# Two of eight down projections, computed by halves of the tokens

**Trace summary.** One profiled execution on the slowest core, in us unless ns is written; L12 is line 12 of the kernel. 1 busy time (PEld: TensorE's weight loads), 2 busy tenths in 40 slices (PEclk: granted clock), 3 DMA queues, 4 the chain that ended last, 5 costly groups with the idle time before them and its releaser, 6 DMA issues.

```text
span 1972.8 us, 33924 instructions
## 1 busy us (share of the span) xinstructions
PE 1939.4 (98%) x14995; PEld 1804.8 (91%) x14995; DVE 1421.1 (72%) x1645; ACT 1044.6 (53%) x1250; POOL 100.6 (5%) x114
## 2 busy tenths in 40 slices
PE   7999999999999998999999999999999999999999
PEld 6999889999999995999999998799999999889998
DVE  7776677876787565777587658887758765778763
ACT  6554556654555444654365455665536544566542
POOL 3000001000200001100000000010000000001000
PEclk9999999999999998999999999999999999999999
DMA  7656534665665683565666554356566656445653
GB/s 231 187 185 185 163 129 135 204 192 177 209 194 184 194 246 85 185 194 186 202 189 196 189 189 129 108 171 192 182 203 192 192 184 184 147 128 172 193 192 106
DMA packets 336384, 350.45 MB, mean 178 GB/s; under 512 B 10077, under 2 KB 331886, under 8 KB 336238
## 3 DMA queue, kind: packets, MB, share of 16 engines
q1 hardware_dynamic: 331742, 343.58, 54.8%
q10 hardware_dynamic: 4496, 4.70, 1.2%
HBM read 346.04 MB, written 2.22 MB: 177 GB/s over the span
## 4 chain that ended last, share of the span: by engine, by line
PE 92%; DVE 3%; ACT 2%; DMA 2%; issue 1%; POOL 1%; ACTq 0%; SPq 0%; DVEq 0%; POOLq 0%
PE banks L1465 28%; PE banks L1449 21%; PE banks L1444 21%; PE banks L1435 5%; PE banks L1437 4%; PE banks L1436 4%; PE banks L1479 3%; PE banks L1696 1%; PE banks L1749 1%; DMA u_away<-sb_u_pad 1%; ACT sb_w_high L471 1%; PE banks L1716 1%; DVE sb_w_low L809 1%; PE banks L1733 1%; PE banks L1937 1%
## 5 line engine op out<-in xcount | busy, mean ns | idle before, releaser
L809 DVE TENSOR_TENSOR sb_w_low<-sb_raw,sb_w_high 128x2048 fp32r<-128x2048 f32 (+1 forms) x332 | 751.6, 2267 | 212.6 <-ACT sb_w_high L471 212.2
L471 ACT ACTIVATE sb_w_high<-sb_raw 128x2048 fp32r<-128x2048 f32 (+1 forms) x332 | 618.7, 1868 | 129.4 <-DMA sb_raw<-in_ffn_w_down 110.9
L1465 PEld LDWEIGHTS banks<-sb_x_both,sb_w_high 128*128 128x128 f32 x3180 | 409.5, 188 | 27.4
L1465 PE MATMUL banks<-sb_x_both,sb_w_high 128*128 128x256 f32 x3180 | 414.3, 276 | 0.0
L1444 PE MATMUL banks<-sb_x_both,sb_w_high 128*128 128x512 f32 x1226 | 355.4, 394 | 2.2 <-ACT sb_w_high L471 2.2
L1449 PE MATMUL banks<-sb_x_both,sb_w_low 128*128 128x256 f32 x2472 | 353.1, 277 | 0.0
L1449 PEld LDWEIGHTS banks<-sb_x_both,sb_w_low 128*128 128x128 f32 x2472 | 322.6, 188 | 8.9
L1465 PEld LDWEIGHTS banks<-sb_h_both,sb_w_high 128*128 128x128 f32 x1662 | 217.5, 188 | 16.5
L1465 PE MATMUL banks<-sb_h_both,sb_w_high 128*128 128x256 f32 x1662 | 220.3, 276 | 0.0
L1444 PEld LDWEIGHTS banks<-sb_x_both,sb_w_high 128*128 128x128 f32 x1226 | 200.0, 188 | 16.9 <-ACT sb_w_high L471 2.5
L1449 PE MATMUL banks<-sb_h_both,sb_w_low 128*128 128x256 f32 x1216 | 169.6, 276 | 0.0
(11 more groups left out here) (237 smaller groups left out, 2443.1 us busy)
## 6 DMA issues: line engine op xcount, KB each, us to landing
sb_raw<-in_ffn_w_gate SPq DMA_DIRECT2D x88, 1024.0 KB, 5.3
sb_raw<-in_ffn_w_up SPq DMA_DIRECT2D x88, 1024.0 KB, 5.3
sb_raw<-in_ffn_w_down SPq DMA_DIRECT2D x64, 1024.0 KB, 5.1
sb_raw<-in_ffn_w_down SPq DMA_DIRECT2D x32, 768.0 KB, 4.6
sb_raw<-in_fox_w_in SPq DMA_DIRECT2D x24, 1024.0 KB, 5.3
sb_raw<-in_conv_w_pw SPq DMA_DIRECT2D x12, 1024.0 KB, 5.5
sb_raw<-in_diff_w_in SPq DMA_DIRECT2D x12, 1024.0 KB, 5.1
sb_raw<-in_fox_w_out SPq DMA_DIRECT2D x8, 1024.0 KB, 4.9
```

What stands on the lines that cost most here:

```text
L471: act.activation(slot(w_high, b)[:, 0:width(b)], slot(raw, b)[:, 0:width(b)], ACT.Copy).then_inc(S["high_ready"], 1)
L809: dve.tensor_tensor(slot(w_low, b)[:, 0:width(b)], slot(raw, b)[:, 0:width(b)], slot(w_high, b)[:, 0:width(b)].bitcast(F32), ALU.subtract) ...
L1465: return pe.matmul(bank[at][:, half * SEQ:(half + 1) * SEQ], high[:, n * P:(n + 1) * P], m_part, start=first, stop=last, skip_group_check= ...
```

**Old kernel.**

| quantity | value |
|---|---|
| median of 2 runs | 1974.13 us (1973.46 to 1974.81) |
| profiled execution, its own time | 1974.64 us |
| span of the profiled execution | 1972.8 us |
| mean granted TensorE clock | 0.997 |
| TensorE passes (PE), busy | 1939.4 us, 98%, 14995 instructions |
| weight loads (PEld), busy | 1804.8 us, 91%, 14995 instructions |
| VectorE (DVE), busy | 1421.1 us, 72% |
| ScalarE (ACT), busy | 1044.6 us, 53% |

**Computes.**

```python
def _swiglu(h, w_gate, w_up, w_down):
    return (jax.nn.silu(h @ w_gate) * (h @ w_up)) @ w_down

# in layer i, before and after the mixer (D_FF = 2816, D_MODEL = 1024):
x = x + 0.5 * _swiglu(_rms_norm(x, norm_ffn1[i]), ffn1_w_gate[i], ffn1_w_up[i], ffn1_w_down[i])
...
x = x + 0.5 * _swiglu(_rms_norm(x, norm_ffn2[i]), ffn2_w_gate[i], ffn2_w_up[i], ffn2_w_down[i])
```

**Modification.** Two of the eight feed-forward blocks, numbers 3 and 6 counted from 0, compute their down projection with a new function. It treats the tokens 0 to 127 and 128 to 255 by separate passes. In block 3 (`wide`) one pass takes both activation parts of a half, 2 x 128 columns, against the high weights, and one of 128 columns takes the low weights. In block 6 all three products of a half are passes of 128 columns of their own. The other six blocks are as before.

```diff
+HALVED = (3, 6)
...
+            def by_halves(at, n, high, low, m_both, ks, first, last, wide):
+
+                halves = [slice(tt * P, (tt + 1) * P) for tt in range(2)]
+                for k in ks:
+                    for tt, toks in enumerate(halves):
+                        begin = first and k == ks[0] and tt == 0
+                        if wide:
+                            pe.matmul(pair(bank[at][:, :])[:, :, toks], high[:, k, n * P:(n + 1) * P],
+                                      m_both(k)[:, :, toks], start=begin, stop=False, skip_group_check=True)
+                        else:
+                            for part in range(2):
+                                pe.matmul(pair(bank[at][:, :])[:, part, toks], high[:, k, n * P:(n + 1) * P],
+                                          m_both(k)[:, part, toks], start=begin and part == 0, stop=False,
+                                          skip_group_check=True)
+                        ins = pe.matmul(pair(bank[at][:, :])[:, 1, toks], low[:, k, n * P:(n + 1) * P],
+                                        m_both(k)[:, 0, toks], start=False, stop=last and k == ks[-1] and tt == 1,
+                                        skip_group_check=True)
+                return ins
...
-                        ins = few_wide(2 * (T % 2) + n, n, high, low, lambda k: h_both[:, :, first + k, :],
-                                       list(range(last - first)), c == 0, c == len(DOWN) - 1,
-                                       wide_of_chunk(T, c, n))
+                        ks = list(range(last - first))
+                        h_of = lambda k: h_both[:, :, first + k, :]
+                        if f in HALVED:
+                            ins = by_halves(2 * (T % 2) + n, n, high, low, h_of, ks, c == 0, c == len(DOWN) - 1,
+                                            f == HALVED[0])
+                        else:
+                            ins = few_wide(2 * (T % 2) + n, n, high, low, h_of, ks, c == 0, c == len(DOWN) - 1,
+                                           wide_of_chunk(T, c, n))
```

**Predicted.** The prediction took TensorE to bound the kernel where the change acts; 18 us for the first projection and 56 us for the second, 74 us on top of 1974 us, gave 2048 us, with a range of 2030 to 2120 us.

**Effect.** Change in run time: +4.1%.

The changed kernel takes 2052.42 us (median of 2 runs, 2049.16 and 2055.68) where the kernel before takes 1974.13 us. The ratio is 1.0408, with a 95% interval of 1.0384 to 1.0432: slower by 78 us. The profiled execution, at 2049.16 us, has a span of 2047.4 us.

What follows compares the result with a forecast made beforehand.

Steps and rivals of the forecast that it cites:

- Each pass lies on the path that sets the end: Both changed projections: TensorE busy for all 60.00 us of a 60 us window, VectorE and ScalarE for about half.
- The price of a 128-column pass: Both changed projections: 0.110 us each, from an estimated 105 ns load of 128 weight columns against 57 ns by moving columns.
- the term for the second changed projection (block 6): Block 6's down projection: six 128-column passes at 0.110 us replace 0.342 us per product, 176 products, 56 us slower.
- the term of the first changed projection (block 3): Block 3's down projection: two passes at 0.113 us and two at 0.110 replace 0.342 us per product, 18 us slower.
- The sum: Both changed projections together: 18 us and 56 us make 74 us more, with nothing else removed.
- loads would overlap well enough to lose nothing: Rival, changed projections: a 128-column pass takes half of a 256-column one, time stays 1974 us; no separate chance given.
- load and pass would not overlap at all: Rival, short passes: 105 + 57 ns each, about 150 us more in sum, 2124 us; no separate chance given.

**Why the prediction was right in size, and which term was off.**

**The main cause** is the weight load. Before each pass TensorE loads 128 columns of four-byte weights, and that takes about as long as it takes to move 256 columns. With 256-column passes the load hides behind the pass before it: they came every 0.113 us, no slower per column than 512-column passes at 0.230 us. With 128-column passes the load sets the pace. In the stage with 128-column passes alone, a pass came every 0.1117 us, where a 256-column pass had come every 0.113 us, and the stage grew from 60.0 to 117.9 us. With the same passes and only 64 weight columns loaded for each (half of the output columns left out), a pass came every 0.060 us and the stage took 66.6 us. With the full load and only 64 tokens moved, a pass still took 0.11 us as long as the clock was full. One thing stays open: the number of output rows that a pass writes goes with the weight columns loaded, and no run set the two apart.

The Trainium skill, "TensorE: Matmul & The Clock Gate", section "LDWEIGHTS (loading the stationary operand)", says that the time of a load goes by its weight columns over 1.2, in ns; by that figure I estimate 107 ns for 128 columns. The traces come within 5% of it as the time from one load to the next (0.1117 us in block 6), not as the duration of one record, which is about 190 ns. The same page, section "Back-to-back issue gap", gives about 81 ns per matmul for a stream of loads and 128-column matmuls. This case measures 111.7 ns with 128 four-byte weight columns, and the measurement decides.

**Each pass lies on the path that sets the end.** The prediction took TensorE to be the bound and everything else to have slack. That held: TensorE was busy throughout both stages, at a granted clock of 1.00, while VectorE and ScalarE did the same work spread over a longer time. With block 3 alone changed, the kernel took 1995.32 us, 21 us over the kernel before, as that stage had grown by 21.3 us.

**The price of a 128-column pass.** The prediction read it from the durations of loads of 16, 64 and 128 columns, about 0.82 ns a column and so 105 ns for 128, and took 0.110 us. Measured were 0.1117 us, and the term for the second changed projection (block 6), 56 us, came to 57.9 us.

**The step that failed: the term of the first changed projection (block 3).** The prediction gave it 18 us and it measured 21.3 us. It took the price of the 256-column pass, 0.113 us, from passes over 256 tokens in a row and used it for passes over two stretches of 128. With the two kinds of passes set apart in block 3, these took 0.121 us each and the 128-column ones 0.108 us. For 176 products of two passes of each kind that is 80.6 us, and the stage took 80.7. I had expected taking turns to be the cause, but setting the kinds apart gave back only 0.6 us.

**The sum** was 74 us. The two stages together measured 79.2 us, and the median grew by 78.3 us. The span of the profiled execution grew by only 74.6 us. Block 3's projection began 5.4 us earlier in it (918.1 in place of 923.5 us), ahead of anything changed; for one thing, the first 40 us ran at a granted clock of 1.00 against 0.96 in the profile before. That the span grew by nearly the 74 us predicted is therefore luck.

**The two rivals in the prediction.** That loads would overlap well enough to lose nothing (57 ns a pass, 1974 us) and that load and pass would not overlap at all (162 ns a pass, 2124 us) both fell: at 0.1117 us a 128-column pass took about the longer of the two, not the pass alone and not their sum.

**What to carry to other kernels.**

Price a stream of matmuls by the larger of two times, what each one loads and what each one moves, and read the price of a load from how its duration grows with the weight columns. Here the two were level at 128 four-byte weight columns and 256 moving columns; cutting the moving side to 128 columns saved almost nothing per pass, and cutting it on to 64 saved nothing even at the full clock. Keeping the same weights for the next pass does not help as long as the program's matmuls load them again: in block 6 two of every three passes had the same weights, and each of the 1056 passes had its own load. Take the price of a pass from passes with the same layout too, since two stretches cost 0.121 us where one cost 0.113.

**What was not expected of the hardware.**

The granted clock fell when the passes became shorter still. With 128-column passes it stayed at 1.00 for all 117.9 us of block 6. With 64-column passes behind full loads it was 1.00 in the window of 256- and 512-column passes before the stage, stayed at 1.00 over the stage's first 5.0 us, averaged 0.70 over its first 13.1 us, and was 0.50 from 1660 to 1710 us, the lower of the two levels (1.2 and 2.4 GHz). There a pass took 0.21 us in place of 0.11, and the kernel took 2157.29 us. TensorE counted as busy all the time, at both levels. What made the clock fall was not tried.
